# An expert layer with 152 token columns in its up and 192 in its down projection, 40 tokens' products spread onto the dense columns, and eight down units as plain fp32

## The diff under test

The dense part of the up projection takes 152 tokens (DU), that of the down projection 192 (DV). So 104 tokens have a `u` pass and 64 a `v` pass, 168 passes in place of 176. For the 40 tokens from 152 to 191 the products of the `u` passes (gelu, times gate) are laid by a small matmul (`scatter`) into the table of gates, and their spread writes X directly; 48 spreads in place of 42. N_LATE is 88: 16 `u` passes and all 64 `v` passes run in the down projection. The eight units of the pairs in PLAIN are not cut: each is eight plain fp32 matmuls of 192 columns on the loaded weights. The first unit of `v` has another buffer and is loaded after a late spread.

```diff
...
+PLAIN = (12, 26, 40, 54)
...
-ND = 168
-LAST_ROWS = 8
-LAST_PARTS = 128 // LAST_ROWS
+DU = 152
+DV = 192
...
+GROUPS = ((152, 8), (160, 32), (192, 32), (224, 32))
...
-    plan += [("peer_v", T["peer_v"][u], UNIT, 2) for u in range(128)]
+    plan += [("peer_v", T["peer_v"][u], UNIT, 0 if u // 2 in PLAIN else 2) for u in range(128)]
...
-    DEEP = (128 * ND, OFF_HN, OFF_HN + 1024, OFF_GB + 1024)
+    DEEP = (OFF_HN, OFF_HN + 1024, OFF_GB + 1024, 24576)
...
-    X = V(0, 128, ND)
+    X = V(0, 128, DV)
...
-    hU = V(SCO, 8, ND)
...
+    hU = V(SCO, 8, DU)
...
+    DOWN = [g for g in range(N_GROUPS) if GROUPS[g][0] >= DV]
+    SHARED = [g for g in range(N_GROUPS) if GROUPS[g][0] < DV]
...
+    row_h = [w_rows[:, 0:1024], w_rows[:, 1024:2048], V(SCO + 2048, 1024), V(SCO + 3072, 1024)]
...
-    passes = [("u", p) for p in range(N_ROWS)] + [("v", p) for p in range(N_ROWS)]
...
+    passes = [("u", p) for p in range(N_ROWS)]
+    passes += [("v", p) for g in DOWN for p in range(ROW_FIRST[g], ROW_FIRST[g + 1])]
...
-    N_PASS, N_FIRST, N_BETWEEN, N_LATE, N_ONES = len(passes), 16, 23, 100, 3
+    N_PASS, N_FIRST, N_BETWEEN, N_LATE, N_ONES = len(passes), 16, 23, 88, 3
...
+        if s >= DU // 4:
+            return "pool" if k in (1, 2) else "vector"
         if k == 0:
             return "vector"
         return "pool" if k == 1 or k == 2 and s % 2 else "scalar"
...
-        n_spread = ND // 4
+        n_spread = DV // 4
...
+        scatter = {GROUPS[g][0] // 4: g for g in SHARED}
...
+                    if s in scatter:
+                        yield "scatter", scatter[s]
                     yield "ones", s
...
-                e.wait_ge(*mm_done["spread", ND // 4 - NRAW + i - first_v])
+            if first_v <= i < first_v + len(ONES_AT):
+                e.wait_ge(*mm_done["spread", DV // 4 - len(ONES_AT) + i - first_v])
...
-                ins = mm(pb(j % 2, 2, ND)[:, m, :], w[:, k, :], src[:, k, 0:ND], k == 0, k == 7)
+                ins = mm(pb(j % 2, 2, DU)[:, m, :], w[:, k, :], src[:, k, 0:DU], k == 0, k == 7)
...
+        def scatter(g):
+            first, n = GROUPS[g]
+            bank[6].take(e, "scatter", g)
+            e.wait_ge(*rows_v["wide", g])
+            mm(pb(6, 512)[:, 0:n], row_wide, part_sum[n], True, True).then_inc(*mm_done("scatter", g))
...
-                        row_sums(*ROW_SUMS[j, m])
+                        row_sums(ROW_SUMS[j, m])
+                    if j in PLAIN:
+                        plain_unit(2 * j + m)
+                        continue
...
-                            mm(pb(k, 2, ND), h[:, cols], both_parts[:, m, :, 0:ND], first, False)
-                            ins = mm(pb(k, 2, ND)[:, 0, :], l[:, cols], hi[:, m, 0:ND], False, False)
+                            mm(pb(k, 2, DV), h[:, cols], both_parts[:, m, :, 0:DV], first, False)
+                            ins = mm(pb(k, 2, DV)[:, 0, :], l[:, cols], hi[:, m, 0:DV], False, False)
...
+        def plain_unit(u):
+            w = raw(first_v + u)
+            e.wait_ge(*raw_in(first_v + u))
+            for k in range(8):
+                ins = mm(pb(k, 2, DV)[:, 0, :], w[:, 128 * k:128 * k + 128], X[:, u, 0:DV], False, False)
+            ins.then_inc(*plain_done("unit", u))
...
+            if s >= DU // 4:
+                e.wait_ge(*bank[6]["scatter", shared_group(s)])
+            for k in range(4):
+                if one_hot_by(s, k) == "vector":
+                    ins = ts(ob[:, k, :], iota, ibT[:, n + k:n + k + 1], gT[:, n + k:n + k + 1], ALU.is_equal, ALU.mult)
+            ins.then_inc(*ones_v("a_and_b", s))
+        def scatter(g):
+            first, n = GROUPS[g]
+            own = slice(ROW_FIRST[g], ROW_FIRST[g + 1])
+            e.wait_ge(*bent["rows", g])
+            tt(row_a[:, own], row_a[:, own], row_g[:, own], ALU.mult).then_inc(*rows_v("gated", g))
+            e.wait_ge(*rows_v["gated", g])
+            if g != SHARED[0]:
+                e.wait_ge(*mm_done["scatter", SHARED[SHARED.index(g) - 1]])
+            parts = 128 // n
+            tt(row_wide.rearrange("p (a b) -> p a b", a=parts), B(row_a[:, own].unsqueeze(1), [128, parts, n]),
+               B(part_own[n].unsqueeze(2), [128, parts, n]), ALU.mult).then_inc(*rows_v("wide", g))
+            e.wait_ge(*mm_done["scatter", g])
+            e.tensor_copy(gT[:, first:first + n], pb(6, 512)[:, 0:n]).then_inc(bank[6].sem, 1)
         def empty_gates(s, cols):
+            if s >= DU // 4:
+                return
...
+                        if name != "peer_v" or j not in PLAIN:
+                            chunk()
+                        if m == 0 and hf == 0 and j + 1 < units // 2 and (name != "peer_v" or j + 1 not in PLAIN):
                             cut_pair(name, j + 1, src_of(j + 1), ready)
...
+                if s >= DU // 4:
+                    bk = 2 + s % 4
+                    e.wait_ge(*mm_done["spread", s])
+                    copy(X[:, :, 4 * s:4 * s + 4], pb(bk, 4, 128).rearrange("p t b -> p b t")).then_inc(bank[bk].sem, 1)
+                elif cols < 128:
...
-                e.wait_ge(*gated["spread", ND // 4 - 1])
+                e.wait_ge(*gated["spread", DU // 4 - 1])
+                e.wait_ge(*bank[2 + (DV // 4 - 1) % 4]["spread", DV // 4 - 1])
...
```

More of the change, by code:

```diff
@@ L274, in build_in @@
         end[plan[i][0]] = n + 1
+    cut_before = [sum(i < first for i, _ in chunks) for first in range(len(plan) + 1)]
     last_cut = {i: n for n, (i, _) in enumerate(chunks)}
@@ new lines, in build_in @@
+    part_sum = {32: sm("i32"), 16: sm("bones")[:, 8:24], 8: sm("bones")[:, 40:48]}
+    PART_AT = (12288, 8192, 11264)
+    part_h = {g: V(PART_AT[i], 8, 128) for i, g in enumerate(SMALL)}
+    part_pick = {g: V(9728 + 128 * i, 128) for i, g in enumerate(SMALL)}
+    part_bank = {g: (7, 5, 4)[i] for i, g in enumerate(SMALL)}
+    H_ORDER = [g for g in range(N_GROUPS) if GROUPS[g][1] == 32] + SMALL
+    N_H = 2 * N_GROUPS
+    N_H_FIRST = 6
+    passes = [("u", p) for p in range(N_ROWS)]
+    passes += [("v", p) for g in DOWN for p in range(ROW_FIRST[g], ROW_FIRST[g + 1])]
@@ L559, in row_slot @@
+    SUMS_AT = {g: sum(GROUPS[f][1] for f in DOWN if GROUPS[f][0] < GROUPS[g][0]) for g in DOWN}
+    ROW_SUMS = {}
+    for g in DOWN[:-1]:
+        ROW_SUMS[min(62, 4 + 64 * (last_pass("v", g) + 1 - N_LATE) // (N_PASS - N_LATE)), 0] = g
+    row_bank = (6, 7, 2, 3, 4, 5, 6, 7, 2, 3)
     def row_slot(g):
@@ L649, in sync_program @@
                 e.wait_ge(x_in[1], 16)
[L650 to L655, removed]
-                e.wait_ge(*mm_done["spread", ND // 4 - NRAW + i - first_v])
+            if first_v <= i < first_v + len(ONES_AT):
+                e.wait_ge(*mm_done["spread", DV // 4 - len(ONES_AT) + i - first_v])
             if before is not None and before >= 0 and plan[before][0] == "peer_u":
                 e.wait_ge(*u_done["unit", before - first_u])
+            elif before is not None and before >= first_v and (before - first_v) // 2 in PLAIN:
+                e.wait_ge(*plain_done["unit", before - first_v])
             elif before is not None and before >= 0:
@@ L1209, in pick @@
                 if t == 1:
[L1210 to L1214, removed]
+                    e.wait_ge(parts_in, 16)
+                    for g in SMALL:
+                        bank[part_bank[g]].take(e, "parts", g)
+                        mm(pb(part_bank[g], 384), part_pick[g], V(SEL2 + 512, 384), True, True).then_inc(*mm_done("parts", g))
                 yield
@@ L1239, in rows_of_h, with rows_of @@
             e.wait_ge(*bank[7]["norm", 5])
-            for n in range(4):
-                bk, first, half = row_bank[n], 192 + 32 * (n // 2), n % 2
+            rows_of(range(N_H_FIRST))
+        def rows_of(ns):
+            for n in ns:
+                g, bk, half = H_ORDER[n // 2], row_bank[n], n % 2
+                first, tokens = GROUPS[g]
+                if tokens < 32:
+                    e.wait_ge(*copied["part input"])
                 bank[bk].take(e, "rows", n)
                 for k in range(4):
+                    if tokens < 32:
+                        ins = mm(pb(bk, 4, 128)[:, k, :], part_h[g][:, 4 * half + k, :], ident, True, True)
+                        continue
                     for sg in range(4):
@@ L1247, in rows_of_h, with row_sum, row_sums @@
                 ins.then_inc(*mm_done("rows", n))
[L1248 to L1254, removed]
-        def last_rows_of_h():
[L1258 to L1267, removed]
+        def last_rows_of_h():
+            rows_of(range(N_H_FIRST, N_H))
+        def scatter(g):
[3 more added lines that the diff above has]
+            mm(pb(6, 512)[:, 0:n], row_wide, part_sum[n], True, True).then_inc(*mm_done("scatter", g))
+        def row_sum(g, k):
+            n, o = GROUPS[g][1], 2 * DV + SUMS_AT[g]
             if k == 0:
[L1269 to L1273, removed]
+                e.wait_ge(*rows_v["pass", last_pass("v", g)])
```

(54 more changed lines are left out.)

115 lines of the change are left out of this document (62 added, 53 removed).

## What the kernel has to compute

```python
def peer_ffn(h, wq, keys, u_tab, v_tab):          # ht: 128 tokens of h
    ...
        q = (ht @ wq).reshape(t, PEER_HEADS, 2, PEER_DK)
        sa = jnp.einsum('thd,hnd->thn', q[:, :, 0], keys[0])
        sb = jnp.einsum('thd,hnd->thn', q[:, :, 1], keys[1])
        ...                                       # top 16 of the sums: eidx; softmax: g
        u = u_tab[eidx]                           # (t, 8, 16, 1024)
        v = v_tab[eidx]
        a = jax.nn.gelu(jnp.einsum('thkd,td->thk', u, ht))
        return jnp.einsum('thk,thkd->td', g * a, v)
```

## The kernel as it stood

| | us |
|---|---|
| median of 3 runs | 1418.06 (1413.27 to 1424.66) |
| the profiled execution's own time | 1409.76 |
| its span, first to last instruction | 1407.7 |
| TensorE (PE) busy | 1377.9 (98%) |
| VectorE (DVE) busy | 1136.7 (81%) |
| ScalarE (ACT) busy | 772.1 (55%) |
| GpSimd (POOL) busy | 475.7 (34%) |

### Its profile

The page is one execution under the profiler, slowest core; times in us unless marked ns, Lnnn a source line. Parts: engine busy times, 40 slices in busy tenths (PEclk is TensorE's granted clock), DMA queues, the critical chain, the costliest instruction groups (busy, mean ns, idle before and its releaser), DMA issues.

```text
span 1407.7 us, 28155 instructions
## 1 busy us (share of the span) xinstructions
PE 1377.9 (98%) x10837; PEld 1282.2 (91%) x10837; DVE 1136.7 (81%) x2313; ACT 772.1 (55%) x1574; POOL 475.7 (34%) x436
## 2 busy tenths in 40 slices
PE   9899999998999999999999999999999999999998
PEld 7678998877889998888889999999999999999998
DVE  5776996787768889977567899577777799999997
ACT  6875886853356455577564301243333366666665
POOL 7800001000200000001100023588887577568671
PEclk9999999999999999999999999999999999999999
DMA  8305554652369899943344589999999999999994
GB/s 271 97 16 184 172 174 143 194 179 76 120 216 341 308 323 345 314 162 110 116 140 137 169 325 363 374 384 377 374 384 380 401 401 394 400 372 397 394 383 156
DMA packets 102579, 371.78 MB, mean 264 GB/s; under 512 B 11424, under 2 KB 11568, under 8 KB 102320
## 3 DMA queue, kind: packets, MB, share of 16 engines
q1 hardware_dynamic: 68096, 245.71, 49.6%
q0 software_dynamic: 26576, 97.02, 18.1%
q10 hardware_dynamic: 7776, 27.27, 5.4%
HBM read 368.90 MB, written 1.05 MB: 263 GB/s over the span
## 4 chain that ended last, share of the span: by engine, by line
PE 85%; DVE 6%; DMA 4%; ACT 3%; issue 1%; POOL 1%; DVEq 0%; ACTq 0%
PE ps L672 83%; DVE arena L1427 2%; DMA arena<-in_u_rows,arena 2%; DMA arena<-in_peer_u 2%; DVE w_lo L1427 2%; ACT arena L2354 1%; ACT w_hi L2357 1%; PE ps L890 1%; POOL arena L3274 1%; POOL arena L3285 1%; PE ps L1017 0%; ACT arena L2357 0%; DVE arena L2210 0%; PE ps L847 0%; DVE arena L1559 0%
## 5 line engine op out<-in xcount | busy, mean ns | idle before, releaser
L2357 ACT ACTIVATE w_hi<-arena 128x512 fp32r<-128x512 f32 x680 | 422.0, 626 | 268.1 <-PE ps L672 258.6
L1427 DVE TENSOR_TENSOR w_lo<-arena,w_hi 128x512 fp32r<-128x512 f32 x680 | 454.0, 689 | 131.8 <-ACT w_hi L2357 128.8
L672 PE MATMUL ps<-act_hi_lo,w_hi 128*128 128x256 f32 (+1 forms) x2496 | 547.8, 313 | 3.5 <-DVE w_lo L1427 2.1
L672 PE MATMUL ps<-arena 128*128 128x168 f32 (+7 forms) x4798 | 469.5, 279 | 12.1 <-issue 3.4
L672 PEld LDWEIGHTS ps<-arena 128*128 128x128 f32 (+3 forms) x4798 | 441.0, 165 | 35.8 <-issue 16.3
L672 PE MATMUL ps<-act_hi_lo,w_lo 128*128 128x168 f32 (+1 forms) x1760 | 456.6, 260 | 0.1
L672 PEld LDWEIGHTS ps<-act_hi_lo,w_hi 128*128 128x128 f32 x2496 | 422.0, 190 | 9.0 <-issue 4.5
L672 PEld LDWEIGHTS ps<-act_hi_lo,w_lo 128*128 128x128 f32 x1760 | 337.4, 192 | 0.2 <-issue 0.2
L672 PE MATMUL ps<-w_hi,act_hi_lo 128*128 128x512 f32 (+2 forms) x960 | 300.5, 388 | 7.6 <-DVE w_lo L1427 3.2
L3274 POOL DMA_INDIRECT arena<-in_v_rows,arena x88 | 197.3, 2242 | 97.9 <-DVE arena L1433 92.8
L672 PEld LDWEIGHTS ps<-w_hi,act_hi_lo 128*128 128x128 f32 x960 | 179.3, 188 | 48.8 <-issue 9.7
(11 more groups left out here) (106 smaller groups left out, 723.3 us busy)
## 6 DMA issues: line engine op xcount, KB each, us to landing
arena<-in_w_ff SPq DMA_DIRECT2D x128, 512.0 KB, 4.2
arena<-in_peer_u SPq DMA_DIRECT2D x128, 512.0 KB, 6.4
arena<-in_peer_v SPq DMA_DIRECT2D x128, 512.0 KB, 6.3
arena<-in_w_ada ACTq DMA_DIRECT2D x48, 512.0 KB, 6.4
arena<-in_w_glu SPq DMA_DIRECT2D x16, 512.0 KB, 4.4
arena<-in_peer_wq SPq DMA_DIRECT2D x16, 512.0 KB, 3.6
arena<-in_w_in SPq DMA_DIRECT2D x12, 512.0 KB, 5.5
arena<-in_w_conv SPq DMA_DIRECT2D x12, 512.0 KB, 4.3
```

Source lines behind the costliest of these rows:

```text
L672: return e.matmul(o, l, r, start=start, stop=stop)
L1427: return e.tensor_tensor(o, a, b, op)
L2357: return e.activation(o, a, ACT.Copy)
```

## A guess before measuring

TensorE was taken to bound both places where the change acts; -17 us in the up projection and +21 us in the down projection gave about +4, less a little for lighter transfers: likeliest no change, 1420 us, range 1401 to 1437.

## On the chip

About level: a run takes 0.43% more time than it did.

The change made the kernel slower by less than half a per cent: 1423.48 us in the median of 20 runs (1418.13 to 1426.31) against 1416.89 us for the kernel before (1409.78 to 1426.07); the ratio is 1.0043, 95% interval 1.0025 to 1.0060. On another chip the same two kernels stood at 1423.07 and 1411.48 us, ratio 1.0092 (1.0066 to 1.0118).

The account below looks back on a forecast made before the run.

Parts of the forecast that it names:

- -17 us in the up projection: Up projection: 152 columns in place of 168, less six more spreads, give -21 us, of which some -17 count.
- +21 us in the down projection: Down projection: pairs and plain units take 296 us against 273, +23, less 2 for one group of row sums.
- a little for lighter transfers: Whole kernel: lighter transfers take a little, given no size, off the sum of about +4 us.
- a floor of about 123 ns: Down projection pairs: the 168-wide matmul probably stays at its floor at 192; only the 336-wide one grows, +21 ns a pair.
- The eight plain units: Down projection: eight uncut units are 128 records at some 157 ns, 20 us.
- one group and 2 us: Down projection: one group of row sums falls away, which takes 2 us off the +23 us.
- the rival for this term: Down projection: VectorE sets the pace in place of TensorE; named with the experiments, no chance given.
- 27 us for narrower columns: Up projection: 152 columns in place of 168 take about 13 ns off each of 2048 records.
- 6 for spreads: Up projection: six more spreads, 24 tokens of two records at about 120 ns, put 6 us back.
- counted 4 us for them: Up projection: the earliest units wait for transfers, so of -21 us only some -17 count.
- No wait in the down projection ends on gathers, VectorE passes or cuts: Down projection: eight gathers of 0.5 MB, some VectorE passes and 16 cuts fall away, but no wait ends on them.
- The rival named for the slow side: Up projection: GpSimd's extra one-hots or gathers pace it, only 5 us come back, 1434 us; slower by over 1% 0.23.

## Looking back

### Why the prediction was right, and where a step of it was not

The prediction was 1420 us, no change to speak of, out of -17 us in the up projection, +21 us in the down projection and a little for lighter transfers. The kernel took 1423.48 us against 1416.89 us before (ratio 1.0043, 1.0025 to 1.0060; on another chip 1.0092, 1.0066 to 1.0118). The forecast of no change and the range held, and one of the two large terms did. That the median came so near is in part luck: the up projection gave back some 12 to 14 us less than forecast and the down projection cost 3 to 5 us less, so the sum of the two measured terms was about +13 us and not +4, while the ratio alone moved by 0.5% between two chips, more than the forecast change.

**The main cause of the outcome is the wider down projection.** From its first matmul to TensorE's end it took 281.6 us before, and 299.5 and 297.9 us in two traces after. With its matmuls narrowed back to 168 columns, and nothing else undone, it took 282.3 us, and the kernel 1406.66 us where the whole change took 1423.07 us on the same chip. So 24 columns more cost some 16 us, and without that price the change would have been a gain, 0.9968 of the kernel before (0.9950 to 0.9986).

**The term of the down projection was right in its mechanism and a little large.** It was +21 us, on the reading that the narrow matmul of a pair sits on a floor of about 123 ns and only the wide one grows. The pair went from 267 to 285 ns, 18 ns and not 21; times 960 that is 17 us. The eight plain units took 20.4 us, as forecast, 3 more than the pairs in their place, and two groups of row sums fewer gave about 3.5 us back, where the prediction counted one group and 2 us. That makes 17 us, where the traces with a full clock in that stage differ by 16.3. Scaling the pair by its 576 to 504 columns would have given 38 ns, twice what came. The Trainium skill, "TensorE: Matmul & The Clock Gate", section "LDWEIGHTS (loading the stationary operand)", gives a weight load as its columns divided by 1.2 in ns, by estimate 107 ns for 128 columns. The rows of before give 123 ns for a matmul of 256 columns where the estimate has 107, so a floor by weight loads fits in kind and not in size; no run here separates the load from the matmul, and none measures the narrow one by itself.

VectorE was the rival for this term: it was busy for 98% of the stretch in the kernel before (264.7 of 270 us), and the change takes cuts off it. Starts at an even 266 to 267 ns, across the bounds of the cuts, spoke for TensorE, and the run at 168 columns confirmed it: the pace followed the columns although VectorE's work was that of the changed kernel.

**The step that failed is the -17 us of the up projection.** It took 27 us for narrower columns, less 6 for spreads, and let four fifths of it count. In the traces the down projection began 5.4 us earlier in one and 3.2 us earlier in the other. With the up projection narrowed alone, in the kernel before, the time did not fall at all: 1413.00 against 1411.34 us, and TensorE idled 23.0 us in place of 4.5 between 800 and 1120 us. What stood in the way is not one thing:

- Ahead of the turn of the last picked experts 41 units of `u` are worked off, 8.5 us cheaper after the change by the forecast 13 ns a record (41 units x 16 records). The turn, three matmuls that transpose what VectorE has picked, came at 881.0 us before and at 877 to 883 us in all later traces but one, with 152 or 168 columns and with four or six buffers. It waits for VectorE's picking: with two more buffers for `u` the waits for loads there fell from 5.6 to 1.0 us, and one wait of 9.49 us for VectorE took their place. With the turn put four units later, TensorE waited 7.03 us for ScalarE instead, but ScalarE had itself been idle for 11.34 us until VectorE had picked. VectorE was busy for 39.0 of the 40 us ahead of 880 us before and 38.3 after. The prediction had laid these waits to transfers alone and counted 4 us for them. That narrower units cannot pay there is shown by the unmoved turn; that earlier picking would make them pay was not tried.
- Behind the turn the prediction read the chain of waits, which ran through TensorE alone for its last 171 us, as room to gain. But gathers and transfers were full at the same time. With the up projection narrowed alone and 88 gathers, the stretch from the turn to the first down matmul took 239.1 us, 238.9 before; the transfers stood at 0.98 to 1.00 of their time, 372 to 385 GB/s, and TensorE's part of the chain of waits from 880 to 1125 us fell from 76.8% to 21.0%, while gathers of `u` rows had 31.4% and GpSimd's one-hots and issues of gathers 24.9%. Whether the rate of transfers or GpSimd's turns hold a gather back was not separated. The change takes 12 gathers out of the stretch, and only then can TensorE set the pace: with the columns put back to 168 in the changed kernel the stretch took 245.6 us with 92.4% of that chain on TensorE, about what six more spreads add to the 238.9 (6.7 us; the prediction had 6). With 152 columns it took 235.2 to 239.6 us in seven traces of the kernel after and its variants. So the narrowing was worth 6 to 10 us there, where 87 units of 16 records were due to give 18.1 us at 13 ns each, and six spreads took 6.7 of it. In the two traces of the kernel after itself the transfers stand at 0.93 to 0.99 of their time, and TensorE is idle for 7.6 and 8.8 us between 880 us and the first down matmul, 2.5 before.
- One of these waits is new: the first `v` unit lost its early buffer, is loaded behind the last `u` unit, and TensorE stands still for 2.70 us before its first down matmul. Loaded early, the kernel took 1421.23 us (1.0072, 1.0056 to 1.0087, beside 1.0092 for the change): 2 us at the most, not told apart from nothing.

How the remaining loss behind the turn divides between loads, gathers, GpSimd and the change of stage is left open; two traces of the changed kernel differ in it, with 67.6% and 10.7% of the chain from 880 to 1125 us on TensorE.

**"No wait in the down projection ends on gathers, VectorE passes or cuts"** was right: TensorE has no idle time in that stretch before or after, so 16 cuts less bought nothing there. The gathers do not fall away there, as the prediction had it: the up projection has 12 passes fewer and the down projection 80 in place of 76. The rival named for the slow side, that only 5 us come back because GpSimd's one-hots or the gathers pace the up projection, is what happened in size and, behind the turn, in part in kind. Its 1434 us did not come, with the down projection at 16 to 18 us and not 21.

A busy TensorE told nothing here: 98% of the span before, 97% after. The Trainium skill, "Perfetto Trace Analysis", section "Identifying the Most-Contended Engine", says that the busy share of matmuls is not a good measure of how close a kernel is to its limit, because they are pipelined. The traces here agree that it is no measure of what can be gained: TensorE counts as 100.0 of 100 us busy from 1000 to 1100 us in the kernel before, and with narrower matmuls alone the stretch got no shorter.

### What to carry to other kernels

Before counting a saving on the busiest engine, look for the event in its stretch that another engine times: a point that stays at the same microsecond whatever the matmuls cost gives back nothing ahead of it. Where the chain of waits stays on one engine, look also at what else is full in the same stretch: it bounds what a cheaper matmul can gain. Price a column separately in each stage by the starts of successive matmuls, since a narrow one beside a wide one may not scale with columns. And when one wait is removed and the time stays, look where the same microseconds appear next, and what that engine was itself waiting for; here they went from loads to VectorE, and then to ScalarE, which was idle until VectorE was done.

### What the runs showed of the hardware

The granted TensorE clock fell to its lower level behind the gap at the start of the down projection, 1.2 in place of 2.4 GHz. Windows of PE of the kernel after (window, length, busy with count, granted clock, DMA share, GB/s):

```profile
1115.00:1117.00 2.00, 2.00 (x13) 0.76 1.02 410
1117.00:1119.00 2.00, 2.00 (x9) 0.50 1.01 406
1119.00:1121.00 2.00, 2.00 (x15) 0.89 1.01 369
1121.00:1123.00 2.00, 2.00 (x17) 1.00 1.01 410
```

TensorE had stood idle for 2.70 us until 1114.48 us; then the clock was below full between 1115 and 1121 us, and 9 records fit into 2 us where 17 do at the full clock. Against 17 in each, the three windows lack 14 records of about 142 ns each (half a pair): some 2 us lost on top of the gap. In the kernel before the stage changed without such a gap, and the windows from 800 to 1120 us all show 1.00. In the second trace of the kernel after the gap was 1.91 us, the clock stayed full, and the stage was 1.6 us shorter:

```profile
1117.00:1119.00 2.00, 2.00 (x16) 1.00 1.05 424
```

So a gap can cost again through the clock. Not each one does: in the first trace the clock was at 0.50 behind a gap of 2.29 us at 803 us and at 1.00 behind one of 2.01 us at 853 us. With the up projection narrowed alone the clock fell twice behind 880 us, to 0.50 at 940 and at 1101 us, for some 4 us each, so a part of what narrower matmuls gave may have gone back that way; that was not separated.

With a granted clock of 1.00 the pace of the pairs was not always the same either: 290 ns until about 1305 us and 284 behind it in the trace with the first `v` unit loaded early, 285 in the others of that width. No cause was found.

The distance of the same two kernels depended on the chip: 1.0043 in the first comparison and 1.0092 in a later one, with intervals that do not meet. The median of the kernel before was 1416.89, 1411.48 and 1424.73 us in three comparisons. Differences of half a per cent are therefore taken only between kernels that ran on one chip; for the runs with the up projection widened again and with the turn put later there is no such kernel after.
